# A decoder layer on eight cores: norm work cut into smaller units, and a new order of up, down and norm units

## The chip, the cores and the metric

The kernel runs on all 8 cores of one Trainium2 chip. Each core computes one of the 8 sequences of the batch with the same program and the full weights; the cores exchange nothing. The metric is the device time in microseconds of the slowest core. An engine is named as in the profile: PE (TensorE), ACT (ScalarE), DVE (VectorE), POOL (GpSimd), SP (the engine that issues DMAs here).

## The reference

For each sequence x of 4096 positions by 1024 features:

```
proj = x @ w_in                                  # 1024 x 2304
oa = rms_norm(window attention, 8 heads, 2 kv heads)   # 512 wide
ob = rms_norm(dilated attention, 3 patterns, 8 heads)  # 512 wide
h = layer_norm(ALPHA * x + concat(oa, ob) @ w_o, ln1_g, ln1_b)
u = causal_dwconv(h @ w_up, conv_w, conv_b)      # width 3, 5632 channels
ff = (gelu(u[:, :2816]) * u[:, 2816:]) @ w_down
out = layer_norm(ALPHA * h + ff, ln2_g, ln2_b)
```

## The kernel before

There are three phases with a barrier between them. Phase A projects x to queries, keys and values; phase B computes both attentions. The change leaves both alone. Phase C, from some 1100 us to the end, does everything from the RMS norms on.

Everything in phase C is stored with features on the 128 partitions and positions on the free axis. A tile of positions is 512 long, so there are 8 tiles; 1024 features are 8 chunks m, 2816 are 22 chunks j. The work on a tile is cut into closures called units. Each engine executes its own instructions strictly in the order in which the units were emitted, so the order of the units is the schedule; semaphores derived from reads and writes do the rest.

- `up_units(t)`: 22 units `u_up(j)`. PE multiplies the normed tile by two 128-column blocks of w_up (16 matmuls of 128x512) into two of four PSUM banks. ACT converts both banks to `yg` and `yv` with scale and bias, DVE adds the two other taps of the convolution (four wide instructions, from tile 1 on four tiny ones on the border, and two copies to `uh`), ACT applies gelu to `yg`, and POOL multiplies `yg` by `yv` into `gT`. Since ACT takes its instructions in order, the conversion of the next unit stands behind the gelu of this one, which waits for DVE.
- `down_units(t)`: 8 units `u_down(m)`. PE does 22 matmuls into the one bank 6, and DVE adds the result to `h1`. The weights of the next one, 704 KB, are issued on POOL's queue, behind the gate product of the up unit emitted before.
- `F_units(t)`: all that makes the normed tile: `u_load` (16 DMAs on SP), `u_rsq` (8 squares on ACT), `u_rmm` (for two halves: 4 matmuls with ones, Ln and Exp), `u_rn` (8 scalings on DVE), 8 `u_wo(m)` (8 matmuls with w_o, one addition on DVE), and the units of `ln_units`.
- `ln_units`: two `u_sq` (8 pairs of Copy and Square on ACT in all), `u_mm` (16 matmuls with ones), `u_stats` (ACT, DVE, Ln and Exp on ACT, DVE), four `u_norm` of two chunks each (two DVE tensor_tensors a chunk; one ACT instruction a chunk, two in the first layer norm).
- `L2_units(t)`: the second layer norm, through the same `ln_units`, in place on `h1`, and `u_store`, 8 DMAs on POOL's queue.

`at`, `sq`, `stA` and banks 0 and 1 are shared by `F_units` and `L2_units`.

A stage t (0 to 8) is the stretch of list A that holds the ups of tile t and the downs of tile t-1. In stages 1 to 7 it has 30 slots; the downs stand in slots 2, 5, 9, 13, 16, 20, 24 and 27. List Bs holds the other units, each with the slot behind which it is emitted, one to a slot: the 20 units of `F_units(t+1)` and the 9 of `L2_units(t-1)` from slot 27, which run on into the next stage. So in stage 1 F begins at slot 0, and from stage 2 on at slot 6, behind the rest of L2. Stage 0 has only ups, stage 8 only the last 8 downs, with the rest of L2 of tile 6 between them and L2 of tile 7 behind.

Of the kernel before, what the change touches and what calls it, by code (L numbers as in the profile page):

```python
# [164 lines left out]
def build_nc(upto="C", debug=False):  # L165
# [64 lines left out]
    with ExitStack() as es0:  # L230
# [229 lines left out]
        with ExitStack() as esC:  # L460
          if upto == "C":
# [34 lines left out]
            def ln_units(src, t_src, gcol, bcol, dst32, t_d32, dstbf, t_dbf, cpb, t_cpb, sqb, t_sqb,  # L496
# [4 lines left out]
                def u_sq(m0):  # L501
                    def f():
                        for m in range(m0, m0 + 4):
                            act(cpb(m), src[:, m, :], AF.Copy, reads=[t_src[m]], writes=[t_cpb[m]])
                            act(sqb(m), src[:, m, :], AF.Square, reads=[t_src[m]], writes=[t_sqb[m]])
                    return f
                units += [u_sq(0), u_sq(4)]
# [8 lines left out]
                def u_stats():  # L516
                    act(mean[:], banks[bkA][:, :], AF.Copy, reads=[tbk[bkA]], writes=[t_st[0]], scale=1.0 / D)
                    act(mv[:], banks[bkA][:, :], AF.Square, reads=[tbk[bkA]], writes=[t_st[1]], scale=1.0 / D)
                    stt("dve", mv[:], banks[bkB][:, :], 1.0 / D, mv[:], ALU.mult, ALU.subtract,
                        reads=[tbk[bkB], t_st[1]], writes=[t_st[1]])  # L520
                    act(lr[:], mv[:], AF.Ln, reads=[t_st[1], t_eps], writes=[t_st[2]], bias=epsl[:, 0:1])
                    act(lr[:], lr[:], AF.Exp, reads=[t_st[2]], writes=[t_st[2]], scale=-0.5)
                    stt("dve", nmr[:], mean[:], -1.0, lr[:], ALU.mult, ALU.mult,
                        reads=[t_st[0], t_st[2]], writes=[t_st[3]])
                units.append(u_stats)

                def u_norm(m0):
                    def f():
                        for m in range(m0, m0 + 2):
                            tb = m % 2  # L530
                            tt_("dve", tmp[tb][:], src[:, m, :], lr[:], ALU.mult, reads=[t_src[m], t_st[2]], writes=[t_tmp[tb]])
                        for m in range(m0, m0 + 2):
                            tb = m % 2
                            tt_("dve", tmp[tb][:], tmp[tb][:], nmr[:], ALU.add, reads=[t_tmp[tb], t_st[3]], writes=[t_tmp[tb]])
                        for m in range(m0, m0 + 2):
# [7 lines left out]
                units += [u_norm(0), u_norm(2), u_norm(4), u_norm(6)]  # L543
# [23 lines left out]
            def F_units(t):  # L567
# [12 lines left out]
                def u_rsq():  # L580
                    for c in range(8):
                        act(sq[:, c, :], at[:, c, :], AF.Square, reads=[t_at[c]], writes=[t_sq[c]])
                units.append(u_rsq)

                def u_rmm():
                    for gi in range(2):
# [6 lines left out]
                units.append(u_rmm)  # L593

                def u_rn():
                    for gi in range(2):
                        for c in range(4 * gi, 4 * gi + 4):
                            stt("dve", at[:, c, :], at[:, c, :], col(C_GATT + c), stA[2 * gi][:], ALU.mult, ALU.mult,
                                reads=[t_at[c], t_stA[2 * gi], t_cst], writes=[t_at[c]])
                units.append(u_rn)  # L600
# [101 lines left out]
            DPOS = [2, 5, 9, 13, 16, 20, 24, 27]  # L702
            A = []
            base = {}
            for t in range(NTT + 1):
# [3 lines left out]
                if ups and downs:  # L709
                    ui = di = 0  # L710
                    for k in range(30):
                        if di < 8 and k == DPOS[di]:
                            A.append(downs[di]); di += 1
                        else:
                            A.append(ups[ui]); ui += 1
# [3 lines left out]
            pos_floor = 0  # L719
            for t in range(NTT + 1):  # L720
                if t + 1 < NTT:
                    fu = F_units(t + 1)
                    p0 = max(base[t], pos_floor)
                    for i, u in enumerate(fu):
                        Bs.append((p0 + i, u))
                    pos_floor = p0 + len(fu)
                if t >= 1:
                    lu = L2_units(t - 1)
                    p0 = max(base[t] + (27 if t < NTT else 7), pos_floor)
                    for i, u in enumerate(lu):  # L730
                        Bs.append((p0 + i, u))
                    pos_floor = p0 + len(lu)
# [84 lines left out]
```

How the kernel before makes its waits and increments, by code:

```python
            def run(e, engine):  # L127
                waited = {}
                for o in self.ops[e]:
                    for d in o.deps:
                        s, v = d.signal
                        k = id(s)
                        if waited.get(k, 0) < v:
                            engine.wait_ge(s, v)
                            waited[k] = v
                    if o.fn is None:
                        continue
                    inst = o.fn(engine)
                    if o.is_dma:
                        inst.then_inc(o.signal[0], 16)
                    elif o.needed:
                        inst.then_inc(o.signal[0], 1)
```

## Time and profile before

| | us |
|---|---|
| two timed runs | 2791.41 and 2766.14, median 2778.77 |
| the profiled execution | 2740.83 |
| its span on the slowest core (core 4) | 2739.3 |
| spans of the eight cores | 2713.3 to 2739.3 |
| mean granted TensorE clock, by core | 0.795 to 0.807 |

The page tells of core 4. Its span and the time of the profiled execution differ by 1.5 us. All times of the trace are counted from the start of the span. A busy matmul group includes its modelled end, so the start of the next group is the better mark of when one was done.

### The profile page before, as it was taken

How to read it: one execution, taken by the hardware profiler on the slowest of the kernel's cores; microseconds unless marked ns; L12 is line 12 of the kernel's file. 1: busy time of each engine (PE TensorE's matmuls, PEld its weight loads, DVE VectorE, ACT ScalarE, POOL GpSimd, SP SyncE). 2: the span in 40 equal slices, each digit the busy share in tenths (PEclk: the TensorE clock that was granted, in tenths of full speed). 3: DMA queues.
4: the chain of work that ended last, by engine and by line, in shares of the span. 5: the costliest groups of instructions: out<-in, count | busy, mean ns of one | idle time of the engine just before them, and what ended most of it. 6: DMA issues, size and time to landing. Idle time of an engine off the chain costs nothing.

```text
span 2739.3 us, 34581 instructions; the slowest of 8 cores (2713.3 to 2739.3 us)
## 1 busy us (share of the span) xinstructions
PE 2009.7 (73%) x9520; PEld 882.2 (32%) x9520; DVE 1484.8 (54%) x3272; ACT 1291.2 (47%) x1944; POOL 339.6 (12%) x353
## 2 busy tenths in 40 slices
PE   4797737468685876487787796796786786787885
PEld 1333313234343433132333332332332332332332
DVE  0111107667676767355556655655755755745753
ACT  0111117876757566355444435435435535535443
POOL 1000010000000000012111211211211211211221
PEclk9999865555655555688898998998898898998998
DMA  9999970030101000522333522522522532532433
GB/s 134 151 149 136 141 166 32 31 124 1 62 1 62 1 16 1 169 83 81 113 109 93 163 85 83 166 83 83 170 93 69 170 94 68 170 94 83 150 101 123
DMA packets 182536, 267.64 MB, mean 98 GB/s; under 512 B 29264, under 2 KB 154320, under 8 KB 177872
## 3 DMA queue, kind: packets, MB, share of 16 engines
q1 hardware_dynamic: 132544, 165.81, 19.7%
q0 software_dynamic: 49808, 99.63, 18.6%
q8 instruction: 85, 1.39, 0.2%
q14 instruction: 99, 0.81, 0.1%
HBM read 258.06 MB, written 63.44 MB: 117 GB/s over the span
## 4 chain that ended last, share of the span: by engine, by line
PE 48%; ACT 20%; issue 14%; DVE 9%; DMA 6%; another core or an unknown queue 2%; POOL 1%; ACTq 0%; DVEq 0%; SPq 0%; POOLq 0%
PE pall L198 46%; ACT sb_yg L207 3%; ACT sb_yv L207 3%; ACT sb_sq L207 2%; DVE sb_tmpA L211 2%; ACT sb_rec L207 2%; ACT sb_at L207 2%; DVE sb_yg L216 2%; DMA sb_xb<-xT 2%; ACT sb_lnl L207 2%; DVE sb_yv L216 2%; ACT sb_h L207 2%; PE bt L371 1%; DMA sb_w_in_bf<-w_in 1%
## 5 line engine op out<-in xcount | busy, mean ns | idle before, releaser
L198 PE MATMUL pall<-sb_h1b,sb_wu 128*128 128x512 bf16 x2816 | 708.8, 411 | 189.8 <-DVE sb_uh L225 171.3
L216 DVE SCALAR_TENSOR_TENSOR sb_yg<-pall,sb_cst,sb_yg 128x511 f32<-128x511 f32 x352 | 261.9, 744 | 481.4 <-ACT sb_yg L207 433.9
L198 PEld LDWEIGHTS pall<-sb_h1b,sb_wu 128*128 128x128 bf16 x2816 | 290.5, 104 | 595.4 <-issue 318.6
L211 POOL TENSOR_TENSOR sb_gT<-sb_yg,sb_yv 128x512 bf16<-128x512 f32 x176 | 231.9, 1317 | 1274.3 <-ACT sb_yg L207 1033.5
L198 PE MATMUL pall<-sb_gT,sb_wd 128*128 128x512 bf16 x1408 | 326.4, 389 | 43.6 <-DMA sb_wd<-wdn_d 30.8
L207 ACT ACTIVATE sb_pt<-pall 128x512 bf16<-128x512 f32 (+1 forms) x512 | 284.8, 560 | 148.5 <-PE pall L198 139.2
L198 PE MATMUL pall<-sb_xb,sb_w_in_bf 128*128 128x512 bf16 x1152 | 267.1, 395 | 94.2 <-DMA sb_xb<-xT 40.4
L207 ACT ACTIVATE sb_yg<-sb_yg 128x512 f32<-128x512 f32 x176 | 110.8, 630 | 418.7 <-DVE sb_yg L216 415.4
L211 DVE TENSOR_TENSOR sb_pt<-sb_pt,sb_epair 128x512 bf16<-128x512 bf16 (+1 forms) x512 | 203.7, 400 | 180.0 <-ACT sb_pt L207 109.1
L198 PE MATMUL pall<-sb_pt,sb_vaug 128*128 128x128 bf16 x1872 | 287.2, 296 | 16.1 <-DVE sb_pt L211 12.7
L198 PE MATMUL pall<-sb_qT,sb_kT 64*128 64x256 bf16 (+1 forms) x1024 | 212.8, 417 | 68.2 <-ACT sb_pt L207 68.2
L216 DVE SCALAR_TENSOR_TENSOR sb_yv<-pall,sb_cst,sb_yv 128x511 f32<-128x511 f32 x352 | 260.3, 739 | 0.0
L225 DVE CAST sb_pj<-pall 128x512 bf16<-128x512 f32 x72 | 49.6, 691 | 310.2 <-PE pall L198 276.7
L207 ACT ACTIVATE sb_yg<-pall,sb_cst 128x512 f32<-128x512 f32 x176 | 134.9, 766 | 170.8 <-PE pall L198 169.1
L198 PEld LDWEIGHTS pall<-sb_gT,sb_wd 128*128 128x128 bf16 x1408 | 139.2, 100 | 223.2 <-issue 70.0
L198 PEld LDWEIGHTS pall<-sb_pt,sb_vaug 128*128 128x128 bf16 x1872 | 153.6, 124 | 141.6 <-issue 129.9
L198 PEld LDWEIGHTS pall<-sb_xb,sb_w_in_bf 128*128 128x128 bf16 x1152 | 114.9, 100 | 245.8 <-issue 121.2
L207 ACT ACTIVATE sb_pj<-pall 128x512 bf16<-128x512 f32 x72 | 42.8, 597 | 314.3 <-PE pall L198 280.2
L207 ACT ACTIVATE sb_h<-sb_tmpA,sb_cst 128x512 f32<-128x512 f32 x128 | 100.2, 806 | 138.5 <-DVE sb_tmpA L211 138.4
L371 PE MATMUL bt<-sb_ident,sb_vT 128*128 128x128 bf16 x416 | 50.3, 295 | 148.5 <-ACT sb_vaug L207 118.7
L211 DVE TENSOR_TENSOR sb_acc<-pall,sb_acc 128x256 f32<-128x256 f32 x256 | 154.2, 609 | 0.5
L198 PE MATMUL pall<-sb_at,sb_wo_bf 128*128 128x512 bf16 x512 | 134.6, 392 | 21.0 <-DVE sb_at L216 19.7
(55 smaller groups left out, 1821.5 us busy)
## 6 DMA issues: line engine op xcount, KB each, us to landing
sb_wu<-wup_d SPq DMA_DIRECT2D x88, 1024.0 KB, 5.7
sb_wd<-wdn_d POOLq DMA_DIRECT2D x64, 704.0 KB, 4.5
projT_d<-sb_pj SPq DMA_DIRECT2D x8, 2304.0 KB, 38.9
sb_x<-xT SPq DMA_DIRECT2D x64, 256.0 KB, 7.6
yT<-sb_h POOLq DMA_DIRECT2D x64, 256.0 KB, 6.4
wup_d<-w_up POOLq DMA_DIRECT2D x8, 1408.0 KB, 57.8
sb_xb<-xT POOLq DMA_DIRECT2D x8, 1024.0 KB, 45.1
sb_qT<-projT_d SPq DMA_DIRECT2D x8, 1024.0 KB, 7.1
```

The source lines that it names most:

```text
L198: e.matmul(o, lhsT=l, rhs=r, start=s, stop=t), reads, writes)
L207: return e.activation(out=o, in_=i, func=fn, **kw)
L211: return P.op(eng, lambda e, o=out, a=in0, b=in1, p=op: e.tensor_tensor(out=o, in0=a, in1=b, op=p), reads, writes)
L216: e.scalar_tensor_tensor(out=o, in0=a, scalar=s, in1=b, op0=p0, op1=p1), reads, writes)
L225: return P.op(eng, lambda e, o=out, i=in_: e.tensor_copy(out=o, in_=i), reads, writes)
L371: a=vT[ki][:, st:st + r * 127 + 1:r]: e.transpose(o, a, ident[:]),
```

## The change

`u_sq`, `u_rsq`, `u_rn` and `u_norm` are cut into smaller units: one chunk in each `u_sq` and `u_norm`, two in each `u_rsq` and `u_rn`. `u_rmm` is cut in two by its halves, `u_stats` before its Ln. `F_units` has 38 units after it, `L2_units` 20. No instruction is added or removed, and the tiles and buffers are the same.

List A of stages 1 to 7 is new: up 0, down 0, up 1, down 1 and so on to down 7 in slots 0 to 15, then ups 8 to 21 in slots 16 to 29. F of the next tile is spread over slots 0 to 15 (unit i behind slot i*16 // 38), L2 of the tile before over slots 16 to 29 (16 + i*14 // 20). Both now lie wholly inside their stage. In stage 8 all of L2 of tile 7 stands behind the last down.

```diff
--- before.py
+++ after.py
@@ -500,11 +500,11 @@
 
                 def u_sq(m0):
                     def f():
-                        for m in range(m0, m0 + 4):
+                        for m in range(m0, m0 + 1):
                             act(cpb(m), src[:, m, :], AF.Copy, reads=[t_src[m]], writes=[t_cpb[m]])
                             act(sqb(m), src[:, m, :], AF.Square, reads=[t_src[m]], writes=[t_sqb[m]])
                     return f
-                units += [u_sq(0), u_sq(4)]
+                units += [u_sq(m) for m in range(8)]
 
                 def u_mm():
                     for m in range(8):
@@ -518,21 +518,24 @@
                     act(mv[:], banks[bkA][:, :], AF.Square, reads=[tbk[bkA]], writes=[t_st[1]], scale=1.0 / D)
                     stt("dve", mv[:], banks[bkB][:, :], 1.0 / D, mv[:], ALU.mult, ALU.subtract,
                         reads=[tbk[bkB], t_st[1]], writes=[t_st[1]])
+                units.append(u_stats)
+
+                def u_stats2():
                     act(lr[:], mv[:], AF.Ln, reads=[t_st[1], t_eps], writes=[t_st[2]], bias=epsl[:, 0:1])
                     act(lr[:], lr[:], AF.Exp, reads=[t_st[2]], writes=[t_st[2]], scale=-0.5)
                     stt("dve", nmr[:], mean[:], -1.0, lr[:], ALU.mult, ALU.mult,
                         reads=[t_st[0], t_st[2]], writes=[t_st[3]])
-                units.append(u_stats)
+                units.append(u_stats2)
 
                 def u_norm(m0):
                     def f():
-                        for m in range(m0, m0 + 2):
+                        for m in range(m0, m0 + 1):
                             tb = m % 2
                             tt_("dve", tmp[tb][:], src[:, m, :], lr[:], ALU.mult, reads=[t_src[m], t_st[2]], writes=[t_tmp[tb]])
-                        for m in range(m0, m0 + 2):
+                        for m in range(m0, m0 + 1):
                             tb = m % 2
                             tt_("dve", tmp[tb][:], tmp[tb][:], nmr[:], ALU.add, reads=[t_tmp[tb], t_st[3]], writes=[t_tmp[tb]])
-                        for m in range(m0, m0 + 2):
+                        for m in range(m0, m0 + 1):
                             tb = m % 2
                             act(dst32[:, m, :], tmp[tb][:], AF.Identity, reads=[t_tmp[tb], t_cst], writes=[t_d32[m]],
                                 scale=col(gcol + m), bias=col(bcol + m))
@@ -540,7 +543,7 @@
                                 act(dstbf[:, m, :], tmp[tb][:], AF.Identity, reads=[t_tmp[tb], t_cst], writes=[t_dbf[m]],
                                     scale=col(gcol + m), bias=col(bcol + m))
                     return f
-                units += [u_norm(0), u_norm(2), u_norm(4), u_norm(6)]
+                units += [u_norm(m) for m in range(8)]
                 return units
 
             wu_list = [(t, jj) for t in range(NTT) for jj in range(NJ // 2)]
@@ -577,27 +580,32 @@
                         dma("sp", x32[:, m, :], xT_v[:, m, tsl], f"x32_{m}", writes=[t_x32[m]])
                 units.append(u_load)
 
-                def u_rsq():
-                    for c in range(8):
-                        act(sq[:, c, :], at[:, c, :], AF.Square, reads=[t_at[c]], writes=[t_sq[c]])
-                units.append(u_rsq)
-
-                def u_rmm():
-                    for gi in range(2):
+                def u_rsq(c0):
+                    def f():
+                        for c in range(c0, c0 + 2):
+                            act(sq[:, c, :], at[:, c, :], AF.Square, reads=[t_at[c]], writes=[t_sq[c]])
+                    return f
+                units += [u_rsq(c0) for c0 in range(0, 8, 2)]
+
+                def u_rmm(gi):
+                    def f():
                         for i, c in enumerate(range(4 * gi, 4 * gi + 4)):
                             mm(banks[gi][:, :], ones[:], sq[:, c, :], i == 0, i == 3, reads=[t_ones, t_sq[c]], writes=[tbk[gi]])
                         a = stA[2 * gi]
                         act(a[:], banks[gi][:, :], AF.Ln, reads=[tbk[gi], t_eps], writes=[t_stA[2 * gi]],
                             scale=1.0 / 512, bias=epsl[:, 1:2])
                         act(a[:], a[:], AF.Exp, reads=[t_stA[2 * gi]], writes=[t_stA[2 * gi]], scale=-0.5)
-                units.append(u_rmm)
-
-                def u_rn():
-                    for gi in range(2):
-                        for c in range(4 * gi, 4 * gi + 4):
+                    return f
+                units += [u_rmm(0), u_rmm(1)]
+
+                def u_rn(c0):
+                    def f():
+                        for c in range(c0, c0 + 2):
+                            gi = c // 4
                             stt("dve", at[:, c, :], at[:, c, :], col(C_GATT + c), stA[2 * gi][:], ALU.mult, ALU.mult,
                                 reads=[t_at[c], t_stA[2 * gi], t_cst], writes=[t_at[c]])
-                units.append(u_rn)
+                    return f
+                units += [u_rn(c0) for c0 in range(0, 8, 2)]
 
                 def u_wo(m):
                     def f():
@@ -699,7 +707,6 @@
             for u in F_units(0):
                 u()
             wd_issue_upto(0)
-            DPOS = [2, 5, 9, 13, 16, 20, 24, 27]
             A = []
             base = {}
             for t in range(NTT + 1):
@@ -707,29 +714,26 @@
                 ups = up_units(t) if t < NTT else []
                 downs = down_units(t - 1) if t >= 1 else []
                 if ups and downs:
-                    ui = di = 0
-                    for k in range(30):
-                        if di < 8 and k == DPOS[di]:
-                            A.append(downs[di]); di += 1
-                        else:
-                            A.append(ups[ui]); ui += 1
+                    for k in range(8):
+                        A.append(ups[k])
+                        A.append(downs[k])
+                    A += ups[8:]
                 else:
                     A += ups + downs
             Bs = []
-            pos_floor = 0
             for t in range(NTT + 1):
                 if t + 1 < NTT:
                     fu = F_units(t + 1)
-                    p0 = max(base[t], pos_floor)
                     for i, u in enumerate(fu):
-                        Bs.append((p0 + i, u))
-                    pos_floor = p0 + len(fu)
+                        Bs.append((base[t] + (i * 16) // len(fu), u))
                 if t >= 1:
                     lu = L2_units(t - 1)
-                    p0 = max(base[t] + (27 if t < NTT else 7), pos_floor)
-                    for i, u in enumerate(lu):
-                        Bs.append((p0 + i, u))
-                    pos_floor = p0 + len(lu)
+                    if t < NTT:
+                        for i, u in enumerate(lu):
+                            Bs.append((base[t] + 16 + (i * 14) // len(lu), u))
+                    else:
+                        for i, u in enumerate(lu):
+                            Bs.append((base[t] + 7, u))
             bi = 0
             for ai, a in enumerate(A):
                 a()
```

## Rows read from the trace of the kernel before

**Rows 1.** The page: first line and part 1 (busy, share, count).
```profile
span 2739.3 us, 34581 instructions; the slowest of 8 cores (2713.3 to 2739.3 us)
...
PE 2009.7 (73%) x9520; PEld 882.2 (32%) x9520; DVE 1484.8 (54%) x3272; ACT 1291.2 (47%) x1944; POOL 339.6 (12%) x353
```

**Rows 2.** Windows: length, busy us by engine, granted clock, DMA share, GB/s.
```profile
1502.00:1706.00 204.00, 156.60 (x632) 64.50 (x631) 122.04 (x280) 97.07 (x149) 37.07 (x38) 0.91 0.36 111
...
2518.00:2660.00 142.00, 124.68 (x546) 53.54 (x545) 93.10 (x204) 63.48 (x98) 37.28 (x38) 0.94 0.38 123
```

**Rows 3.** Waits from 1502 to 2518 us, five stages: us in total, times, longest.
```profile
PE pall L198 <- DVE sb_uh L225: 131.6, 40, 6.8
ACT sb_yg L207 <- PE pall L198: 117.6, 35, 7.4
```

**Rows 4.** Timeline of ACT: where stages 0, 1, 2 and 7 begin.
```profile
1170.98 0.78 ACT L207 ACTIVATE sb_yg<-pall,sb_cst 128x512 f32<-128x512 f32 x1 [0.83 <-PE pall L198]
...
1322.68 0.78 ACT L207 ACTIVATE sb_yg<-pall,sb_cst 128x512 f32<-128x512 f32 x1 [2.77 <-PE pall L198]
...
1509.19 0.78 ACT L207 ACTIVATE sb_yg<-pall,sb_cst 128x512 f32<-128x512 f32 x1 [2.85 <-PE pall L198]
...
2524.06 0.78 ACT L207 ACTIVATE sb_yg<-pall,sb_cst 128x512 f32<-128x512 f32 x1 [1.77 <-PE pall L198]
```

**Rows 5.** Timeline of ACT, stage 2: one up unit alone, then u_rsq.
```profile
1552.93 0.76 ACT L207 ACTIVATE sb_yg<-pall,sb_cst 128x512 f32<-128x512 f32 x1
...
1557.12 0.63 ACT L207 ACTIVATE sb_yg<-sb_yg 128x512 f32<-128x512 f32 x1 [2.77 <-DVE sb_yg L216]
1557.66 4.25 ACT L207 ACTIVATE sb_sq<-sb_at 128x512 bf16<-128x512 bf16 x8
```

**Rows 6.** Timeline of PE, stage 2: two ups, a down, a wo.
```profile
1523.05 5.33 PE L198 MATMUL pall<-sb_h1b,sb_wu 128*128 128x512 bf16 x16 [2.14 <-DVE sb_uh L225]
1531.22 4.91 PE L198 MATMUL pall<-sb_gT,sb_wd 128*128 128x512 bf16 x22 [2.84 <-DMA sb_wd<-wdn_d]
...
1593.48 3.62 PE L198 MATMUL pall<-sb_h1b,sb_wu 128*128 128x512 bf16 x16
1596.93 1.89 PE L198 MATMUL pall<-sb_at,sb_wo_bf 128*128 128x512 bf16 x8
```

**Rows 7.** Timeline of ACT, stage 2: u_stats of the first layer norm.
```profile
1648.18 1.06 ACT L207 ACTIVATE sb_stA<-pall 128x512 f32<-128x512 f32 x2
1650.47 1.28 ACT L207 ACT_TABLE_LOAD   x1 [1.23 <-DVE sb_stA L216]
...
1653.12 0.76 ACT L207 ACTIVATE sb_yg<-pall,sb_cst 128x512 f32<-128x512 f32 x1
```

**Rows 8.** Timeline of DVE, stage 2: a norm unit, then u_rn.
```profile
1543.71 2.36 DVE L211 TENSOR_TENSOR sb_tmpA<-sb_h,sb_stA 128x512 f32<-128x512 f32 x2
1546.00 1.28 DVE L211 TENSOR_TENSOR sb_tmpA<-sb_tmpA,sb_stA 128x512 f32<-128x512 f32 x2
...
1569.46 5.39 DVE L216 SCALAR_TENSOR_TENSOR sb_at<-sb_at,sb_cst,sb_stA 128x512 bf16<-128x512 bf16 x8 [1.48 <-ACT sb_stA L207]
```

**Rows 9.** Timeline of POOL, stage 2: a down's DMA, a gate product.
```profile
1526.59 0.59 POOL L194 DMA_DIRECT2D sb_wd<-wdn_d  x1
...
1544.26 1.26 POOL L211 TENSOR_TENSOR sb_gT<-sb_yg,sb_yv 128x512 bf16<-128x512 f32 x1 [7.70 <-ACT sb_yg L207]
```

**Rows 10.** Timeline of ACT, stage 2: the same norm unit, next conversion.
```profile
1546.77 1.52 ACT L207 ACTIVATE sb_h<-sb_tmpA,sb_cst 128x512 f32<-128x512 f32 x2 [2.71 <-DVE sb_tmpA L211]
1548.20 0.76 ACT L207 ACTIVATE sb_yg<-pall,sb_cst 128x512 f32<-128x512 f32 x1
```

**Rows 11.** Timeline of PE, stage 8: a down, and the end of the downs.
```profile
2677.76 4.91 PE L198 MATMUL pall<-sb_gT,sb_wd 128*128 128x512 bf16 x22 [1.01 <-DVE sb_h L216]
...
2713.16 1.67 PE L198 MATMUL pall<-sb_at,sb_ones 128*128 128x512 bf16 x7
```

**Rows 12.** DMA issues: form, count, KB each, median us from issue to landing.
```profile
sb_at<-accT_d SPq DMA_DIRECT2D x64, 128.0 KB, 6.9
```

## The prediction

> **What bounds the kernel now.** I read the page first, then the windows by stage, the waits, and the timelines of PE, ACT and DVE over one stage. PE is busy 73% of the span [rows 1], and in stage 2 for 156.6 of 204 us at a granted clock of 0.91 [rows 2], so it looks like the bound and is not quite. In five stages PE waits 131.6 us for DVE's `uh` copies, which free an up's banks, 26 us a stage, while ACT waits 117.6 us for PE before converting, 24 us a stage [rows 3]. Two serial resources take turns. The first is PE: 16 up matmuls take 3.45 us from start to start, so a down (22) takes 4.75, a `wo` (8) 1.73 and `u_mm` (16) 3.45 [rows 6]. A stage of 22 ups, 8 downs, 8 `wo` and 40 matmuls with ones is 136.6 us at full clock. The second is the chain through ACT and DVE. ACT converts, waits for DVE's taps, runs the gelu, and only then may convert the next unit: 1552.93 to 1557.66, 4.73 us for an up with nothing else [rows 5], 104 us for 22. Whatever F or L2 puts on ACT between two ups, or makes ACT wait for, lengthens it. PE can be at most two ups ahead, since there are four banks.
>
> I measure stages by the start of the first conversion of their up 0 [rows 4]: stage 0 takes 151.7 us, stage 1 186.5, stages 2 to 6 203.0 each on average (1509.19 to 2524.06 over 5). From the start of stage 7 to the last down's end, at 2713.16 [rows 11], are 189.1 us, and a tail of 26.1 follows.
>
> **What doesn't change.** Every instruction is still there, so the chain's sum and PE's sum stay. Cutting `u_sq` and `u_rsq` changes no price: an ACT square costs 0.52 us in either grain (8 take 4.16) [rows 5], a Copy and Square pair 1.04. `u_rmm`'s halves both fall behind slot 2, so no gelu comes between and no table load is added. What the change moves is which PE work lies beside which chain work, and a few waits inside units.
>
> **Ups 8 to 21 with L2 (slots 16 to 29).** PE has 14 ups and `u_mm`, 52 us. The chain: 14 x 4.73 = 66.2. Eight square pairs add 8.3. `u_mm` waits for the last of them and makes the next conversion wait for 16 + 16 matmuls, +2.9. The first half of the statistics is 1.06. The second half no longer waits 1.23 us for DVE behind the squares [rows 7], but the first norm chunk stands in the same slot: Ln and Exp with their 1.28 us load [rows 7] are some 2.8, then DVE's 0.69 and 1.3 must pass before ACT's 0.71, so 5.5; and the gelu's own load is 1.28. Norm chunks: today one unit of two takes DVE from 1543.71 to 1547.2 and ACT until 1548.20, when the next conversion starts [rows 8, 10], +4.2 us on the chain. The first two DVE operations take 2.36 us where the next two take 1.28 [rows 8]; POOL's gate product runs from 1544.26 to 1545.52 inside them [rows 9]. The Trainium skill, "SBUF — State Buffer", section "SBUF: two separate sides", states that a DVE operation with two SBUF inputs and a GpSimd operation exclude each other for a whole instruction. The trace agrees, with those 1.08 us; by it the cost falls on every norm unit that follows an up, whatever its size. A unit of one chunk then saves only DVE's 0.6 and ACT's 0.7: +2.9 instead of +4.2 for two. Seven chunks remain in slots 24 to 28 as 1, 2, 1, 2, 1; the first meets no product, because the table load delays the gelu (+0.7). So 0.7 + 2 x 4.2 + 2 x 2.9 = 14.9. The sum is 66.2 + 8.3 + 2.9 + 1.1 + 5.5 + 1.3 + 14.9 = 100.2, near half of it with PE idle. Ups after an idle spell took 5.33 instead of 3.62 us [rows 6], which PE's lead of some 7 us hides here.
>
> **Ups and downs 0 to 7 with F (slots 0 to 15).** PE has 8 x 8.2 + 13.8 + 5.2 = 84.6 us, the chain about 82. Balanced sums don't mix freely, so I follow the conversions, up 0's at 0. The load is not late: SP's last wait is for the matmuls of up 21, done some 13 us before, and `at` lands in 6.9 us [rows 12]; were PE less far ahead, those 6.9 us would stand on ACT, since the squares now share the slot. Up 1 converts at 8.9 (4.73 and 8 squares). Up 2: the weights of down 1 are issued on POOL behind up 0's gate product, about 6.3 us behind its conversion and up to 1 us more behind 8 stores, and land in 4.6 [rows 6, 9], so PE waits 2.6 us and the conversion comes at 20.7. Up 3: the last scalings stand in the same slot as `wo` 0, which needs all eight; DVE does up 2's taps and two scalings of 0.66 us [rows 8] first, until 26.4, and PE has nothing else to do for 5.8 us. Then `wo` 0, down 2, three `wo` and up 3 make 15.1: 41.6. Two `wo`, down 3, two `wo` and up 4 make 15.1: 56.7. In both gaps the chain has only 4.73 to do. Up 5: 4.73 and 5 pairs, 66.6. The last three pairs end at 74.5 with up 5's chain; `u_mm` and up 6 follow on PE: 80. Slots 12 and 13 give up 6's chain, statistics, four norm chunks at 1.42 on ACT and the DVE waits between, 15.7; slots 14 and 15 give 4.73, a table load, four chunks and one product, 12.9: 108.6. Ups at the lower clock behind the 5.8 us add one or two. I take 110.5.
>
> So a stage takes 110.5 + 100.2, some 211. The unknown in it is how the gaps fall. Below, the first part can't take less than its PE sum and the two waits, 85 + 3; above, it could take 120, if each down also waits 1 to 2 us for its weights, as today's do in places (2.84) [rows 6].
>
> **The sum.** Stages 2 to 6: 5 x (211 - 203) = +40. Stage 1 also gets a whole L2, which before ran into stage 2: 211 - 186.5 = +24.5. Stage 0 ends F earlier and keeps 6 bare ups: 146.6 by the same count, -5. Stage 7 has no F. Before, its 8 downs lay among 22 ups, PE was busy 124.7 of 142 us [rows 2], and the last of L2 of tile 6 lay beside stage 8's downs. After, 8 pairs come first. Each down's weights start 6.3 us after the conversion of the up before and land 4.6 later, so PE takes 9.6 us a pair instead of 8.2: 77. Then 100.2 of chain, then a down that ends 2 us later and 7 of 5.92 [rows 11], 41.4: 221 against 189.1, +32. The tail does its norm chunks at DVE's 1.2 us instead of 3.0 for two: -2. Together +89.5, say +90 us. The span of 2739.3 becomes 2829. The profiled execution took 2740.8, 38 us under the median of 2778.8; I add the same 90 to the median: 2869.
>
> **Rivals.** (1) Smoother units feed PE. The Trainium skill, "Perfetto Trace Analysis", section "Optimization Strategy", says that interleaving regimes with different bounds may help. As a mechanism here: the first part reaches its floor, 88, since rn, `wo` and squares arrive in small pieces. For it: PE's 26 us of waits a stage. Against: those waits are for the taps of ups with no down beside them, and there are more such now. A stage is 188: 1.5 + 5 x (-15) - 5, stage 7 with 66 us of pairs (+21), tail -2: -59, time 2719. It decides if the first part falls below some 94. (2) Half of it: the first part takes 99, a stage 199: +12.5, -20, -5, +26, -2, so +12 and 2790, no change. (3) The clock falls in the second part. At 1.2 GHz an up takes about 6.7 us, as 5.33 shows partly [rows 6]; behind `u_mm` that is 6 us on the chain, and the first part starts at that clock, 4 more: +10 in 7 stages, +160 and 2939. Against it: short idles leave most of stage 2 at full clock, 0.91 [rows 2].
>
> **How the numbers follow.** A measurement of this kernel tells about 2% from no change, 56 us, so the forecast of +90 is slower. Forecast 0.58, rival 3 0.10 (also slower), rival 2 0.21, rival 1 0.11. With each case's spread: slower 0.68, same 0.22, faster 0.10. The range leaves out rival 1 and the top of rival 3: 2780 to 2935.
>
> **What would show it.** In the profile after: stages 1 to 6 equal at 205 to 218 us; ACT never waiting for PE in slots 16 to 29 and PE busy about half of them, the reverse in slots 4 to 7; PE waiting some 6 us for `at` before `wo` 0; stage 7 some 30 to 40 us longer; more PE waits for `uh` in total. It is wrong if PE's busy time in the first 16 slots is near all of them, or if stage 7 isn't longer.

## The result, and the profile after

The changed kernel took 2888.6 us in the median of 11 runs, against 2765.4 for the kernel before in 10. The ratio is 1.055, 95% interval 1.0515 to 1.0585: 5 to 6% slower, some 150 us. In some executions the cores of one die show a lower granted clock for a part of the time and take longer; the ratios leave out those that are over 1% longer by it, the medians are over all, so the two medians differ by only 123 us. The forecast was +90 us, 3.2% on the median of 2778.8 that it was added to, with a range from 2780 to 2935.

The page of the changed kernel, in the lines of [rows 1]:

```profile
span 2878.7 us, 34479 instructions; the slowest of 8 cores (2841.3 to 2878.7 us)
...
PE 2009.9 (70%) x9520; PEld 880.4 (31%) x9520; DVE 1493.1 (52%) x3272; ACT 1297.4 (45%) x1946; POOL 336.7 (12%) x353
```

PE's work is the same to 0.2 us, 9520 matmuls; its share fell from 73% to 70%. The extra time is idle time. Over stages 2 to 6 the windows of before and after say the same (columns as in [rows 2]): 786.0 us of PE work in 1014.87, then 787.7 in 1089.65.

```profile
1509.19:2524.06 1014.87, 785.97 (x3162) 323.55 (x3161) 611.73 (x1400) 487.29 (x741) 187.27 (x190) 0.89 0.36 112
```
```profile
1520.53:2610.18 1089.65, 787.65 (x3164) 324.18 (x3162) 616.32 (x1400) 489.28 (x742) 183.85 (x190) 0.87 0.32 102
```

Where the time lies is read as before, from the first conversion of up 0 in stages 0, 1, 2 and 7, in the timeline of ACT (compare [rows 4]):

```profile
1153.72 0.78 ACT L207 ACTIVATE sb_yg<-pall,sb_cst 128x512 f32<-128x512 f32 x1 [0.83 <-PE pall L198]
...
1302.09 0.78 ACT L207 ACTIVATE sb_yg<-pall,sb_cst 128x512 f32<-128x512 f32 x1 [0.24 <-PE pall L198]
...
1520.53 0.76 ACT L207 ACTIVATE sb_yg<-pall,sb_cst 128x512 f32<-128x512 f32 x1
...
2610.18 0.76 ACT L207 ACTIVATE sb_yg<-pall,sb_cst 128x512 f32<-128x512 f32 x1
```

and from the timeline of PE in stage 8, where the last down ends at 2852.56 (compare [rows 11]):

```profile
2810.61 6.59 PE L198 MATMUL pall<-sb_gT,sb_wd 128*128 128x512 bf16 x22 [10.39 <-DMA sb_wd<-wdn_d]
2818.22 4.91 PE L198 MATMUL pall<-sb_gT,sb_wd 128*128 128x512 bf16 x22 [1.02 <-DVE sb_h L216]
...
2852.56 1.67 PE L198 MATMUL pall<-sb_at,sb_ones 128*128 128x512 bf16 x7
```

| stretch | before | after | forecast after |
|---|---|---|---|
| stage 0 | 151.7 | 148.4 | 146.6 |
| stage 1 | 186.5 | 218.4 | 211 |
| stages 2 to 6, each | 203.0 | 217.9 | 211 |
| stages 7 and 8, to the end of the last down | 189.1 | 242.4 | 221 |
| tail | 26.1 | 26.1 | 24 |

From up 0 of stage 0 to the last down that is 1698.8 us against 1542.2, +156.7. The two spans differ by 139.4 only because phases A and B, which the change doesn't touch, ended 17.3 us earlier in this execution (1153.72 against 1170.98).

The two parts of stage 3 in the windows (length, busy us of PE, PEld, DVE, ACT and POOL, granted clock, DMA share, GB/s). The first is slots 0 to 15, the second 16 to 29:

```profile
1739.89:1857.53 117.64, 92.69 (x397) 39.26 (x394) 57.55 (x122) 50.63 (x78) 20.08 (x25) 0.92 0.36 113
1857.53:1957.53 100.00, 62.80 (x235) 24.88 (x236) 65.61 (x158) 47.23 (x74) 16.48 (x13) 0.83 0.30 94
```

PE is busy 92.7 of 117.6 us beside the downs, and 62.8 of 100.0 after them. Before, one stage was 156.6 of 204 [rows 2], with no such halves. The waits over 1000 us, nearly five stages (compare [rows 3], 1016 us):

```profile
ACT sb_yg L207 <- PE pall L198: 199.5, 24, 15.8
PE pall L198 <- DVE sb_uh L225: 171.5, 50, 9.6
...
PE pall L198 <- DMA sb_wd<-wdn_d: 50.6, 12, 7.5
```

Both directions grew: PE on the taps from 131.6 to 171.5, and ACT on PE from 117.6 to 199.5, with fewer but longer waits (24 instead of 35). That is the sign of two resources that stand still by turns. PE's wait for a down's weights grew too, to 50.6 us, from 23.6 in the waits of before:

```profile
PE pall L198 <- DMA sb_wd<-wdn_d: 23.6, 10, 4.7
```

### The profile page after: what moved, and what is told of

It is laid out like the page before. It is cut to its first block, busy times and chain, and to the rows that moved or that the text cites. A ratio compares the mean times of both kernels' runs of the same rounds, so it can differ in the third digit from the quotient of the medians.

```text
span 2878.7 us, 34479 instructions; the slowest of 8 cores (2841.3 to 2878.7 us)
## 1 busy us (share of the span) xinstructions
PE 2009.9 (70%) x9520; PEld 880.4 (31%) x9520; DVE 1493.1 (52%) x3272; ACT 1297.4 (45%) x1946; POOL 336.7 (12%) x353
## 3 DMA queue, kind: packets, MB, share of 16 engines
q0 software_dynamic: 49808, 99.63, 17.7%
## 4 chain that ended last, share of the span: by engine, by line
PE 42%; ACT 18%; issue 14%; DMA 12%; DVE 11%; POOL 2%; another core or an unknown queue 1%; ACTq 0%; DVEq 0%; SPq 0%; POOLq 0%
PE pall L198 41%; DVE sb_tmpA L211 4%; DMA sb_wd<-wdn_d 4%; ACT sb_yg L207 4%; ACT sb_yv L207 3%; DMA sb_xb<-xT 3%; DVE sb_yg L216 2%; DVE sb_yv L216 2%; ACT sb_rec L207 2%; DMA projT_d<-sb_pj 2%; ACT sb_lnl L207 2%; PE bt L371 1%; ACT sb_sq L207 1%; DMA sb_w_in_bf<-w_in 1%; ACT sb_at L207 1%
## 5 line engine op out<-in xcount | busy, mean ns | idle before, releaser
L198 PE MATMUL pall<-sb_gT,sb_wd 128*128 128x512 bf16 x1408 | 359.5, 417 | 124.0 <-DMA sb_wd<-wdn_d 86.5
L198 PEld LDWEIGHTS pall<-sb_gT,sb_wd 128*128 128x128 bf16 x1408 | 146.3, 105 | 330.6 <-issue 198.7
L198 PE MATMUL pall<-sb_at,sb_wo_bf 128*128 128x512 bf16 x512 | 124.7, 390 | 37.1 <-DVE sb_at L216 35.1
```

Source lines behind the costliest of these rows:

```text
L198: e.matmul(o, lhsT=l, rhs=r, start=s, stop=t), reads, writes)
```

## The experiments

Stage lengths are read in each trace as above. Two things must be known for them. Phases A and B vary by tens of microseconds between cores and executions (up 0 of stage 0 lies between 1118.9 and 1153.7 us on the eight cores of the changed kernel), so stage lengths tell more than spans. And the granted clock of a stage is not the same on all cores: where that matters I name the core or the stages that I read.

### Grain alone: fine_same_slots

All units are the fine ones, grouped so that they stand in the slots of before:

```diff
+            LNS = [4, 4, 1, 2, 2, 2, 2, 2]
+            FS = [1, 4, 2, 4] + [1] * 8 + LNS
-                    fu = F_units(t + 1)
+                    fu = group(F_units(t + 1), FS)
-                    lu = L2_units(t - 1)
+                    lu = group(L2_units(t - 1), LNS + [1])
```

> The fine units of the change, grouped so that they stand in the slots of before, with the order of ups and downs of before. Theory 1 (the order of ups and downs and the place of F and L2 cost the time, the grain nothing): stages 2 to 6 stay at 203 us within 3, the ratio to before is 0.99 to 1.01. Theory 2 (the grain costs: each norm chunk now needs DVE twice in a row and meets the gate product): some 5 us or more a stage, a ratio of 1.015 or more.

Measured: on cores 0 to 3, stages 2 to 6 took 201.3 us each, against 203.0, and stages 7 and 8 took 194 to 200, against 189 to 193 on the cores of before. The executions, 2736 to 2811 us beside 2745 to 2783 for the kernel before, spread too widely to tell a difference as small as that. In 1.7 us a stage, and 4 us or more lost again at the end, the grain is worth next to nothing. Theory 2 falls.

### Order alone: coarse_new_order

The units of before, list A and the slot formulas of the change (in the diff, the hunk that begins at line 699 of before, and the one after it).

> The coarse units of before in the new order, with the new formulas for their slots. Theory 1: nearly all of the loss is here, stages 1 to 6 at 213 to 222 us, stage 7 longer by 40 us, ratio 1.045 to 1.065. Theory 2: the new order with coarse units loses at most half, ratio 1.00 to 1.03.

Measured: ratio 1.048 (1.0458 to 1.0501); stages 1 to 6 at 211.7, 225.4, 218.3, 219.7, 220.1 and 210.0, stages 7 and 8 together 234.2. With the coarse units the order costs 4.8%, with the fine ones 5.5%. The loss is the order's, with the slots that go with it, and not the grain's; the interval of the one ends below that of the other, but they were run at different times, and I don't read the 0.7% as a price of the grain.

### Where L2 stands: old_order_new_spread

All of the change, but ups and downs in the order of before. Since downs 5 to 7 then come in slots 20, 24 and 27 and L2 of the same tile starts at slot 16, this kernel takes squares of some chunks before the result of their down is added. The instructions and their number are those of the reference's computation, their data are not.

```diff
-                    for k in range(8):
-                        A.append(ups[k])
-                        A.append(downs[k])
-                    A += ups[8:]
+                    DPOS = [2, 5, 9, 13, 16, 20, 24, 27]
+                    (the loop of before)
```

> All of the change but the order of ups and downs: downs stay in slots 2 to 27, F in slots 0 to 15, L2 in 16 to 29. Theory 1, that what matters is that downs stand beside the L2 chain too: slots 16 to 29 take 10 ups at 4.73 us and 34 of L2, some 82 us; slots 0 to 15 have 12 ups and F on the chain, 104 to 115. A stage is 188 to 200 us, ratio 0.97 to 1.00. Theory 3 (it is the shift of L2 into its own stage, beside no wo): stages as long as in the changed kernel, over 210, ratio over 1.03.

Measured: ratio 1.010 (1.0069 to 1.0139); on cores 0 to 5, stage 1 took 203.7 to 203.8 us and stages 2 to 6 204.7 each. So with the downs spread, L2 in its own stage costs stages 2 to 6 next to nothing (203.0 before), and theory 3 falls as the cause of the 218. It isn't free: stage 1, which gets a whole L2, is 17 us longer than before's, and stages 7 and 8 took 200 to 207 us instead of 189 to 193, so from up 0 of stage 0 to the last down it is some 35 us in all. Going on to the changed kernel, where only the order of ups and downs differs, adds some 120. Theory 1's figure was too good by 5 to 17 us. It also shows why the change couldn't keep the spread: L2 in its own stage needs all its downs first.

### The late weights: after_both_dma, after_stores_late, after_wd_early

In slot 1 of stage 3 of the changed kernel the timeline of PE shows where up 2 came too late:

```profile
1741.90 3.62 PE L198 MATMUL pall<-sb_h1b,sb_wu 128*128 128x512 bf16 x16
1745.38 4.01 PE L198 MATMUL pall<-sb_sq,sb_ones 128*128 128x512 bf16 x8
1756.42 6.34 PE L198 MATMUL pall<-sb_gT,sb_wd 128*128 128x512 bf16 x22 [7.03 <-DMA sb_wd<-wdn_d]
1762.59 3.62 PE L198 MATMUL pall<-sb_h1b,sb_wu 128*128 128x512 bf16 x16
1766.05 1.46 PE L198 MATMUL pall<-sb_at,sb_wo_bf 128*128 128x512 bf16 x6
1771.57 1.25 PE L198 MATMUL pall<-sb_at,sb_wo_bf 128*128 128x512 bf16 x2 [4.06 <-DVE sb_at L216]
1772.61 6.79 PE L198 MATMUL pall<-sb_gT,sb_wd 128*128 128x512 bf16 x22
```

Down 1 waits 7.03 us for its weights, and `wo` 0, from 1766.05, gets its last two scalings at 1771.57. The timeline of POOL shows the queue in front of the weights: the product of up 21, eight stores in 4.33 us, the product of up 0, then the issue.

```profile
1740.19 1.27 POOL L211 TENSOR_TENSOR sb_gT<-sb_yg,sb_yv 128x512 bf16<-128x512 f32 x1 [6.39 <-ACT sb_yg L207]
1741.41 4.33 POOL L194 DMA_DIRECT2D yT<-sb_h  x8
1745.75 1.28 POOL L211 TENSOR_TENSOR sb_gT<-sb_yg,sb_yv 128x512 bf16<-128x512 f32 x1
1746.96 0.58 POOL L194 DMA_DIRECT2D sb_wd<-wdn_d  x1
```

From 1746.96 to 1756.42 are 9.5 us, where the nearest case before had 4.6 [rows 6, 9]. These weights landed 9.2 us after their issue, with the stores, 2 MB, issued in the 5.6 us before them, and 1 MB of up weights at 1745.60 on SP's queue. Three kernels take this apart. The first edit moves the stores:

```diff
-                            Bs.append((base[t] + 16 + (i * 14) // len(lu), u))
+                            Bs.append((base[t] + (16 + (i * 14) // len(lu) if i + 1 < len(lu) else 30 + 3), u))
```

(with Bs then sorted by slot). The second puts the issue ahead of the product:

```diff
+                        if t >= 1 and j < 8:
+                            wd_issue_upto((t - 1) * 8 + j + 1)
                         tt_("pool", gT[:, j, :], yg[:], yv[:], ALU.mult, ...)
```

after_both_dma has both:

> The changed kernel with the weights of a down issued ahead of the gate product before them, and the eight stores of a tile moved from slot 29 to slot 3 of the next stage. Theory 1a (the 50 us beyond my sum are weights that come late: behind 8 stores in slot 1, and once a pair in stage 7): PE's wait for sb_wd falls from 86 us to under 30, a stage from 218 to 210 to 213, stages 7 and 8 by 20 us or more, ratio to before 1.02 to 1.04. Theory 4 (the late weights only stand where PE would wait for DVE anyway): under 15 us in all, ratio 1.05 or more.

after_stores_late has the first alone:

> The changed kernel with only the eight stores of a tile moved, from slot 29 to slot 3 of the next stage, behind the weights of downs 1 and 2. If it is the 2 MB of stores that make down 1's weights land late (some 9 us after their issue instead of 4.6), up 2's conversion comes 11 to 13 us behind up 1's instead of 17.4, a stage is 211 to 214 us, and the first down of stage 8 no longer waits for stores. If it is the gate product, the stage stays at 218.

after_wd_early the second alone:

> The changed kernel with only the issue of a down's weights put ahead of the gate product that stood before it. If the stores' data are what delays them in slot 1, stages 1 to 6 gain at most 2 us each and it is stage 7 that gains: its pairs go from 10.4 us to 8.2 on average, 12 to 18 us in all. If the gate product is the cause in both places, stages 1 to 6 fall to 212 too.

| kernel | stages 2 to 6, each | stages 7 and 8 |
|---|---|---|
| changed kernel | 217.9 | 242.4 |
| stores later (core 6) | 215.2 | 232.0 |
| weights earlier | 217.8 | 225.8 |
| both | 211.0 | 215.5 |

The kernels with one edit were executed once each. Both together: ratio 1.033 (1.0256 to 1.0408), in PE's timeline of stage 3 down 1 follows its RMS matmuls with no wait,

```profile
1744.90 4.01 PE L198 MATMUL pall<-sb_sq,sb_ones 128*128 128x512 bf16 x8
1748.77 4.91 PE L198 MATMUL pall<-sb_gT,sb_wd 128*128 128x512 bf16 x22
```

because in POOL's the weights are issued before the product:

```profile
1740.92 0.59 POOL L194 DMA_DIRECT2D sb_wd<-wdn_d  x1
1744.45 1.26 POOL L211 TENSOR_TENSOR sb_gT<-sb_yg,sb_yv 128x512 bf16<-128x512 f32 x1 [2.94 <-ACT sb_yg L207]
```

PE's waits for `sb_wd` fell from 86.5 us to 8.3 over the execution. Theory 1a holds, but neither cause alone explains it. With the stores gone, the weights still stand behind a product that ends 6 us after the conversion; with the issue ahead of the product, they still stand behind the stores. Each edit alone left stages 2 to 6 within 3 us of the changed kernel, both took 7. At 211.0 a stage is what I had added up.

Stage 1 tells that the stores are not the whole of it. No store stands there before the weights of down 1, since the first L2 comes in its slots 16 to 29, and still they landed late. The queues of SP and POOL in the changed kernel, and the answer on these weights:

```profile
1303.92 5.86 SPq L194 DMA_DIRECT2D sb_x<-xT  x8
```
```profile
1308.35 0.59 POOL L194 DMA_DIRECT2D sb_wd<-wdn_d  x1
```
```profile
DMA to landing us min/median/max: 10.8/10.8/10.8
```

They landed 10.8 us after their issue, beside eight loads of x for the next tile, 2 MB, and 1 MB of up weights issued at 1310.44. The window from 1307 to 1317 has the DMA engines busy 96 to 100%. With the stores moved, those of stages 2 to 7 landed in 4.8 to 6.7 us (core 6). So it looks as if whatever fills the DMA engines just before and beside the weights makes them late, in stages 2 to 7 the stores and in stage 1 the loads; for stage 1 no run isolates it. With the issue ahead of the product, stage 1 took 211 to 212 us on seven of the eight cores (215 to 218 in the changed kernel).

### The last up stage: after_stage7_old

In the changed kernel, stage 7 alone gets the order of before, and L2 of tile 6 starts at slot 27 again (one chunk pair a slot, as in fine_same_slots).

```diff
+                if t == NTT - 1:
+                    DPOS = [2, 5, 9, 13, 16, 20, 24, 27]
+                    (the loop of before)
...
+                    if t == NTT - 1:
+                        for i, u in enumerate(group(lu, LNS + [1])):
+                            Bs.append((base[t] + 27 + i, u))
```

> The changed kernel, but stage 7 keeps the order of before (downs in slots 2 to 27, L2 of tile 6 from slot 27 on into stage 8). Stages 1 to 6 stay at 218. Theory 1 (stage 7 is longer since its downs, once spread, now stand first and leave 14 ups to the chain, and L2 of tile 6 has no downs of stage 8 beside it): from the start of stage 7 to the end of the last down 189 to 196 us instead of 242, time 40 to 52 us below the changed kernel's. Rival (the end is longer for another reason, late weights behind the stores): over 215 us.

Measured: stages 7 and 8 take 176.8 us instead of 242.4, stages 2 to 6 stay at 217.9, and the profiled execution took 2827.1 us where the changed kernel's took 2880.3. The gain, 65.6 us, is larger than expected, and larger than the loss there: the end of the changed kernel is 53.3 us longer than that of before (189.1). This stage 7 doesn't inherit the rest of an L2 from stage 6 as before's did; that this makes the 12.3 us beyond the loss is likely, but no run isolates it. So 53 of the 157 us lie at the end, and the order of that one stage, with L2 of tile 6 where it was, takes them all back.

### The chain itself: gelu_late_before, gelu_late_after

The gelu and the product of an up are emitted behind the two conversions of the next up, and before stage 8 the last pair is flushed:

```diff
-                        act(yg[:], yg[:], AF.Gelu_apprx_tanh, ...)
-                        tt_("pool", gT[:, j, :], yg[:], yv[:], ALU.mult, ...)
+                        def late(yg=yg, yv=yv, t_yg=t_yg, t_yv=t_yv, gT=gT, t_gT=t_gT):
+                            (the same two)
+                        pend.append(late)
...
                             act(ybuf[:], banks[bk][:, :], AF.Identity, ...)
+                        flush()
```

> The kernel before, with ACT's gelu and POOL's product of an up emitted behind the conversions of the next up, so that ACT no longer waits for DVE between two ups. Theory 1 (the bound is the chain ACT, DVE, ACT of 4.73 us an up with all that F and L2 hang on it, in turn with PE): a bare up takes 3.5 to 3.8 us, a stage 160 to 180 instead of 203, ratio 0.90 to 0.95. Theory 5 (PE is the bound, as its 73% suggests, the chain only shows beside it): a stage stays above 195, ratio over 0.98.

> The same edit in the changed kernel. Theory 1: slots 16 to 29, bound by the chain alone, gain most (100 us to 70 to 80), so a stage falls from 218 to 180 to 195 and the distance between the two orders shrinks from 140 us to 40 to 100; the first slots keep the wait for the scalings before wo 0 and for the weights. Theory 5: less than 30 us gained in all.

Measured: before with the late gelu has the ratio 0.939 (0.9346 to 0.9435), stages 2 to 6 at 177.3 us; the changed kernel with it 0.977 (0.9742 to 0.9804), stages at 192.0 and 203.5 for stages 7 and 8. The timeline of ACT in the first of them, one up alone:

```profile
1693.79 0.76 ACT L207 ACTIVATE sb_yg<-pall,sb_cst 128x512 f32<-128x512 f32 x1
1694.45 0.76 ACT L207 ACTIVATE sb_yv<-pall,sb_cst 128x512 f32<-128x512 f32 x1
1695.11 0.62 ACT L207 ACTIVATE sb_yg<-sb_yg 128x512 f32<-128x512 f32 x1
1697.30 0.78 ACT L207 ACTIVATE sb_yg<-pall,sb_cst 128x512 f32<-128x512 f32 x1 [1.57 <-POOL sb_gT L211]
```

From conversion to conversion are 3.51 us instead of 4.73 [rows 5], and the gelu at 1695.11 (that of the up before) follows without a wait; what the conversion then waits for is POOL's product, which reads the same buffer. PE has the same matmuls, so theory 5 falls: 26 us of every stage were this chain and not PE. The changed order gains as much, 25.9 us a stage on core 0 against 25.7 (its other cores lie between 188 and 193 us), so the distance between the orders stays at 14.6 us a stage (14.9 without the edit). In the ratios it is 0.038, some 105 us, against 150 without the edit, so that it would shrink to 40 to 100 us was just missed. Stages 7 and 8 shrank it (203.5 against 183.7, +20 instead of +53), and stage 1 (186.3 against 170.1, +16 instead of +32); stages 2 to 6 didn't. In the changed order the part that the chain bounds gained the most, though: in its stage 3 the second part fell from 100.0 to 82.4 us, the first only from 117.6 to 111.7.

### A better version: best_fine, best_dpos, dpos_only

best_fine is fine_same_slots with the late gelu, and with the weights of a down issued right behind the matmuls of the last but one:

```diff
-                        wd_issue_upto(k + 1)
...
                                reads=[t_wd[b], t_gT[j]], writes=[tbk[bk]])
+                        wd_issue_upto(k + 2)
```

best_dpos is best_fine with `DPOS = [1, 3, 5, 8, 19, 22, 24, 26]`, dpos_only the kernel before with this line alone.

> A version made from what was found: order and slots of before, fine units grouped in them, the gelu and product of an up behind the next conversions, and the weights of a down issued right behind the matmuls of the last but one. Theory 1: the fine grain gives 1 to 3 us a stage and the earlier weights 2 to 4 on the 177 of the late gelu alone: 170 to 176, ratio to before 0.92 to 0.935.

> The same with the downs in slots 1, 3, 5, 8, 19, 22, 24 and 26, beside the norm units of L2 and F and none beside wo. Theory 1 (a down is worth most where ACT and DVE have more to do than PE, and costs its 4.75 us in full beside wo): 160 to 170 us a stage, ratio 0.89 to 0.92. Rival (where the downs stand among the ups doesn't matter as long as they are spread over the stage): equal to the former run within 1%.

> The kernel before with those eight slots for the downs and nothing else. Theory 1: the stages of before lose the 2 x 6.8 us that ACT waits for PE beside wo and some of PE's waits for uh: 190 to 198 us a stage, ratio 0.965 to 0.985. Rival: 0.99 to 1.01.

Measured: best_fine 0.947 (0.9368 to 0.9571), where 0.92 to 0.935 was expected, with stages 2 and 3 at 176.0 and 174.5 us and later ones at up to 190, where the granted clock was 0.78 instead of 0.94; against 176.6 and 177.5 in the same two stages of gelu_late_before that is a gain of 1 to 3, and in the total none is seen. best_dpos has stages 2 to 6 at 170.2 us and 172.7 for stages 7 and 8; its five executions lay between 2534 and 2627 us, median 2588, the 13 of the kernel before beside them between 2746 and 2832. It is the fastest kernel here by its stages; how much of its ratio is the new places of the downs can't be told to a per cent.

dpos_only has 0.993 (0.9871 to 0.9982), and my 0.965 to 0.985 was too good. Its stages 2 to 6 on core 7, the slowest, took 191.7, 195.6, 204.9, 205.0 and 193.4. The two of 205 are the clock's. They occur on cores 6 and 7 alone, at a granted clock of 0.76 to 0.77; here stage 4 on core 7 and on core 4:

```profile
1899.73:2104.68 204.95, 179.61 (x634) 69.95 (x633) 120.89 (x280) 98.07 (x149) 37.56 (x38) 0.76 0.35 111
```
```profile
1898.57:2089.70 191.13, 154.13 (x634) 64.01 (x632) 120.82 (x280) 97.97 (x149) 37.63 (x38) 0.90 0.37 119
```

The same matmuls keep PE busy 25 us longer, and the stage takes 14 us more. On the other six cores stages 2 to 6 took 191 to 195 us on average, as expected and 8 to 12 us less than before. The ratio is near 1 because the ends lose most of it again: stage 1 took 193 to 197 us (186.5 before), stages 7 and 8 203 to 214 (189 to 193 before). In best_dpos the windows over 900 us,

```profile
1500.00:2400.00 900.00, 784.43 (x3355) 334.19 (x3354) 652.79 (x1489) 504.54 (x775) 203.90 (x211) 0.94 0.41 134
```

show PE busy 87% of the time at a clock of 0.94. ACT's waits for PE in the same stretch are more than before's 117.6 us [rows 3], since PE now sets the pace in more of it:

```profile
ACT sb_yg L207 <- PE pall L198: 210.8, 55, 11.1
```

## Why the prediction was right

It forecast slower by 3.2%, and it was 5.5%: the way and the mechanism were right, the size was 67 us short of the 157 that the traces show. The time itself, 2869 against 2888.6, came closer than that, and this is luck: the base of 2778.8 was the median of two executions and lay 38 us above the profiled one. From profiled execution to profiled execution the forecast is 2831 and the result 2880. By its own steps:

**The two resources.** Right. The second part of a stage was added up as 100.2 us, and took 100.0 from 1857.53 to 1957.53. The forecast of the single norm chunks holds piece by piece, here in the timeline of ACT of stage 3, a slot with two chunks and one with one:

```profile
1923.57 0.63 ACT L207 ACTIVATE sb_yg<-sb_yg 128x512 f32<-128x512 f32 x1 [2.77 <-DVE sb_yg L216]
1926.31 0.81 ACT L207 ACTIVATE sb_h<-sb_tmpA,sb_cst 128x512 f32<-128x512 f32 x1 [2.11 <-DVE sb_tmpA L211]
1927.71 0.81 ACT L207 ACTIVATE sb_h<-sb_tmpA,sb_cst 128x512 f32<-128x512 f32 x1 [0.59 <-DVE sb_tmpA L211]
1928.43 0.76 ACT L207 ACTIVATE sb_yg<-pall,sb_cst 128x512 f32<-128x512 f32 x1
...
1932.63 0.63 ACT L207 ACTIVATE sb_yg<-sb_yg 128x512 f32<-128x512 f32 x1 [2.77 <-DVE sb_yg L216]
1935.37 0.81 ACT L207 ACTIVATE sb_h<-sb_tmpA,sb_cst 128x512 f32<-128x512 f32 x1 [2.11 <-DVE sb_tmpA L211]
1936.09 0.76 ACT L207 ACTIVATE sb_yg<-pall,sb_cst 128x512 f32<-128x512 f32 x1
```

From the gelu's start at 1923.57 to the next conversion at 1928.43 are 4.86 us, for one chunk (1932.63 to 1936.09) 3.46, against the 0.54 of a bare up. That is +4.3 and +2.9, where the working had +4.2 and +2.9. The late gelu then showed by experiment that the chain sets a stage.

**The first part.** The mechanism was right, one term was mis-sized. By conversions, forecast against measured in stage 3: up 1 at 8.9 and 8.9, up 2 at 20.7 and 26.3, up 3 at 41.6 and 48.1, up 4 at 56.7 and 63.5, up 8 at 110.5 and 117.6. The slip is up 2: the step took 4.6 us for the landing of down 1's weights, plus up to 1 us behind eight stores, and they took 9.5, behind the stores' issue and beside their 2 MB. With it up 2 is 5.6 us late, and the later ones add only 0.9, 0.3 and 0.3. The kernel with both edits puts up 3 at 41.5, against the 41.6 of the working, but that is partly luck: its up 2 comes at 17.7, 3.0 us before the working, as it doesn't wait for weights at all, and `wo` 0 gets its last scalings only 0.8 us before it. The last scalings before `wo` 0 cost PE 5.5 us (1766.05 to 1771.57), forecast 5.8. Downs behind a wait took 6.3 to 6.8 us instead of 4.91, more than the one or two microseconds allowed for the lower clock: 4.7 us together for the three in this part, at a granted clock of 0.76 and 0.70 in the two shown.

**Stage 1**: +31.9 (+28 to +30 on six of the other seven cores), forecast +24.5. Up 2 is late there too, 27.1 instead of 20.7, but not by stores: its weights landed in 10.8 us, beside the loads of x, and the working had 4.6. **Stages 2 to 6**: +74.8, forecast +40, the slip of up 2 five times.

**Stages 7 and 8**: +53.3, forecast +32. The direction and its cause were right, as after_stage7_old shows. The size missed the weights twice: PE waited 11.7 us for down 1's in stage 7 (the first part took 91.1 us, not 77), and 10.4 in stage 8, where eight stores stand before them (from down 0's end to the end 52 us, not 41); POOL's timeline there shows the stores,

```profile
2798.23 1.26 POOL L211 TENSOR_TENSOR sb_gT<-sb_yg,sb_yv 128x512 bf16<-128x512 f32 x1 [5.07 <-ACT sb_yg L207]
2799.43 4.33 POOL L194 DMA_DIRECT2D yT<-sb_h  x8
2805.19 1.07 POOL L194 DMA_DIRECT2D sb_wd<-wdn_d  x2 [1.43 <-issue]
```

and PE's line at 2810.61, shown with the result, is a down behind a wait of 10.39 us. Here the landing took only 5.2 us; the rest is the stores' issue and the 1.43 us behind it.

**The tail**: no gain instead of 2 us. In ACT's timeline

```profile
2857.51 1.28 ACT L207 ACT_TABLE_LOAD   x1 [1.49 <-DVE sb_stA L216]
...
2862.53 0.81 ACT L207 ACTIVATE sb_h<-sb_tmpA,sb_cst 128x512 f32<-128x512 f32 x1 [2.29 <-DVE sb_tmpA L211]
2863.93 0.81 ACT L207 ACTIVATE sb_h<-sb_tmpA,sb_cst 128x512 f32<-128x512 f32 x1 [0.58 <-DVE sb_tmpA L211]
```

a chunk takes 1.40 us and not 1.2, and a table load of 1.28 us stands before Ln which before wasn't needed, since L2 of tile 6 had left that table loaded in stage 8.

**The rivals.** Smoother units that feed PE: ruled out by the stage lengths, and by fine_same_slots for the grain (1.7 us a stage). That half of it works: the first part took 117.6 and not 99. The falling clock: it did fall, 0.83 in slots 16 to 29, and cost nothing there: ACT waits for PE once in that part of stage 3, 2.0 us behind `u_mm`, where the working had 2.9. In the first part the slower downs show 4.7 us where the rival had 4. But slow matmuls aren't what sets the two kernels apart: PE's busy time over stages 2 to 6, slow ones included, is 1.7 us longer of 74.8.

**The signs.** ACT waits for PE 38.7 us in the first part and 2.0 in the second, in stage 3; PE waits for `at` before `wo` 0; PE's waits for `uh` are more in total. Stages 1 to 6 are nearly equal, 216 to 219 us, at the upper end of the 205 to 218. PE was busy 63% of slots 16 to 29, not half, and the end is 53 us longer, not 30 to 40. What would have shown the forecast wrong didn't appear: PE's busy time in the first part is 79% of it, and the end is longer.

What stays open is why the order of before gained as much a stage from the late gelu as the new one, and why spreading the downs otherwise makes the last two stages of dpos_only 14 to 24 us longer.

## What to carry to other kernels

When two serial resources take turns, find the loop that closes across engines before moving units about: here ACT waited in order for DVE between two units, and one pair of instructions emitted later was worth 6%, where finer units were worth next to nothing. Work of the one resource (the downs) must stand beside the excess of the other, over the whole program and in its last stages too; a new order is judged by the sum of the larger of the two in each part, not by the totals. And each DMA belongs to the sum with everything that stands before it on its queue: stores and a product in front of weights cost 7 us a stage here, moving either alone gave under 3, and in stage 1 the weights landed as late beside loads on another queue, without any store.

## What the runs showed of the hardware

- 704 KB of weights issued on POOL's queue right behind 2 MB of stores landed 8.7 to 10.1 us after their issue in stages 2 to 7 of the changed kernel, and beside 2 MB of loads on SP's queue, with no stores, in 10.8 (stage 1); the median of all is 4.5. In stage 8, where 1.43 us lie between the stores' issue and theirs, they landed in 5.2.
- A DVE operation that reads the result of the one just before it starts later. In DVE's timeline in the tail of the changed kernel the second operation of a chunk starts 0.79 us after the first, and the next chunk's first, which reads nothing of it, 0.61 us after that. In the whole trace the first distance is 0.79 us in the median of 128 cases, the second 0.61 of 56. The two add up to the 1.40 us of a chunk, where the working had 1.2.

```profile
2860.95 0.68 DVE L211 TENSOR_TENSOR sb_tmpA<-sb_h,sb_stA 128x512 f32<-128x512 f32 x1
2861.74 0.69 DVE L211 TENSOR_TENSOR sb_tmpA<-sb_tmpA,sb_stA 128x512 f32<-128x512 f32 x1
2862.35 0.68 DVE L211 TENSOR_TENSOR sb_tmpA<-sb_h,sb_stA 128x512 f32<-128x512 f32 x1
```

- The granted clock over slots 16 to 29 of the changed kernel was 0.83, with PE busy 63% in bursts of one up, and 0.92 over slots 0 to 15.
- A lower granted clock cost the kernels different amounts. At 0.76 to 0.78 instead of 0.88 to 0.94 a stage of old_order_new_spread took 209 to 211 us instead of 205, of fine_same_slots 212 instead of 201, of best_fine 189 to 190 instead of 175 to 176.
